# Strassen-like down blocks in another product order, attention scores two units at a time, and three accumulator banks in narrow stages

### What is the reference?

```python
for l in range(DEPTH):
    y = modulate(rmsnorm(h, norm_g[l, 0]), sh1, sc1)
    h = h + 0.5 * g1 * swiglu(y, ffn1_wg[l], ffn1_wu[l], ffn1_wd[l])
    y = modulate(rmsnorm(h, norm_g[l, 1]), sh2, sc2)
    u_a, v_a, q_b, k_b, v_b = split(y @ w_in[l])
    out_a = spatial_gating(u_a, v_a, ...)              # 4 heads of 128
    out_b = dilated_mixture(rope(q_b), rope(k_b), v_b) # 8 heads of 64, (window, dilation)
                                                       # (128,1), (512,4), (2048,16)
    h = h + g2 * (concatenate([out_a, out_b]) @ w_out[l])
    y = modulate(rmsnorm(h, norm_g[l, 2]), sh3, sc3)
    h = h + 0.5 * g3 * swiglu(y, ffn2_wg[l], ffn2_wu[l], ffn2_wd[l])
return rmsnorm(h, final_g)

def swiglu(y, w_gate, w_up, w_down):
    return (silu(y @ w_gate) * (y @ w_up)) @ w_down
```

### What does the change do?

The seven products run in the order 1, 2, 6, 5, 7, 3, 4 instead of 1, 2, 5, 6, 3, 7, 4, and the rotation of weight buffers (`FREED`) and the waits on single products follow it. In narrow stages gate, up and down products rotate through three banks (0 to 2) instead of four. The freed bank 3 takes the attention values (before: bank 6) and, near narrow stages, the sums of the norms (before: bank 7 always); scores of even units take banks 4 and 5, those of odd units 6 and 7, and the scores of two units are issued in one run. The table of positions is new in most of its entries.

```diff
-PROD = ((1, "a", (0, 0), 0), (2, "c", (0, 0), 1), (5, "d", (1, 1), 0), (6, "a", (0, 1), 0),
-        (3, "d", (0, 1), 1), (7, "a", (1, 1), 1), (4, "a", (1, 0), 1))
+PROD = ((1, "a", (0, 0), 0), (2, "c", (0, 0), 1), (6, "a", (0, 1), 0), (5, "d", (1, 1), 0),
+        (7, "a", (1, 1), 1), (3, "d", (0, 1), 1), (4, "a", (1, 0), 1))
...
-FREED = ("x", "11", "21", "s2", "12", "s3", "22")
+FREED = ("x", "11", "s2", "21", "s3", "12", "22")
...
 PLACE = {
-    ("gpsimd", "attention_norms"): {"K": -3000},
-    ("gpsimd", "conversions"): {"E": 7500, "G": 6000, "J": 300},
...
+    ("gpsimd", "attention_norms"): {"P": 6000},
+    ("gpsimd", "conversions"): {"E": 16500},
...
-        self.nt = len(tiles)
-        self.pairs = 3 if wide else 2
+        self.nt, self.wide = len(tiles), wide
...
     def bank(self, n, half):
-        return 2 * (n % self.pairs) + half
+        return 2 * (n % 3) + half if self.wide else (2 * n + half) % 3
...
     def bank(self, m, key):
         b = self.b0 + m
+        if not self.wide:
+            return (b + "acd".index(key)) % 3
         if key == "a":
             return b % 2
-        if not self.wide:
-            return 2 if key == "c" else 3
         return (2 if key == "c" else 3) + 2 * (b % 2)
...
+        narrow = [(stage[l][a].base, stage[l][b].end) for l in range(DEPTH) for a, b in (("E", "H"), ("J", "P"))]
+        for n in norms:
+            n.bank = 3 if any(lo <= n.tail() + 3000.0 < hi for lo, hi in narrow) else 7
...
             def norm_sums():
                 for n in norms:
...
-                    bank_free(7)
+                    bank_free(n.bank)
...
             def scores(at, u):
                 p, r, k = u // 24, (1, 4, 16)[u % 24 // 8], u % 8
-                bank_free(4)
-                bank_free(5)
+                b0 = 4 + 2 * (u % 2)
+                bank_free(b0)
+                bank_free(b0 + 1)
...
-                            mm = e.matmul(ps[:, 4 + h, c:c + 128], lhsT=ka, rhs=qa, start=True, stop=True)
+                            mm = e.matmul(ps[:, b0 + h, c:c + 128], lhsT=ka, rhs=qa, start=True, stop=True)
...
             def values(at, u):
...
-                bank_free(6)
+                bank_free(3)
...
             def attention(at):
                 for u in range(96):
                     yield at.at(u)
                     if u % 24 >= 2:
                         values(at, u - 2)
-                    scores(at, u)
+                    if u % 2 == 0:
+                        scores(at, u)
+                        scores(at, u + 1)
...
             def attention_exp():
                 for at in AT:
                     for u in range(96):
-                        yield at.at(u) + 1500.0
+                        yield at.at(u) + (1500.0 if u % 2 == 0 else 2600.0 - at.step)
```

More of the change, by code:

```diff
@@ new lines @@
+    ("gpsimd", "out_weights"): {"P": -6000},
[6 rows of a table added]
+    ("scalar", "silu_cond"): {"J": -2700},
[7 rows of a table added]
+    ("sync", "mixer_stores"): {"I": 1500},
[3 rows of a table added]
+    ("tensor", "attentions"): {"K": -1500},
+    ("tensor", "gatings"): {"D": -1500, "E": -1500, "I": 3000},
+    ("tensor", "main"): {"G": -600, "I": 1500, "J": -400, "K": 700, "L": 300, "N": 800, "O": -1500, "Q": -300, "Z": 3000},
+    ("tensor", "norm_sums"): {"E": -700, "Q": -1500},
+    ("vector", "attention_masks"): {"F": -3000, "K": 2200},
+    ("vector", "attention_sums"): {"J": 300},
@@ L90 @@
     ("vector", "cond_rows"): {"E": 1600, "J": 8200, "O": 1500},
[3 rows of a table removed]
[3 rows of a table added]
     ("vector", "mixer_gating"): {"D": -3000},
[L95 to L98, removed]
+    ("vector", "mixer_ropes"): {"I": 1500},
+    ("vector", "norm_scale"): {"A": -1500, "C": -1500, "D": -3000, "E": 1500, "I": -300, "N": 1800, "O": 600, "R": 3000},
@@ L99 @@
+    ("vector", "square_sums"): {"A": 300, "D": -700},
+    ("vector", "weight_sums"): {"A": -6000, "E": -9000, "G": -6000, "H": 800, "J": -9300, "K": 3400, "O": -6000, "P": 2300, "Q": 700},
 }
@@ L227, in __init__ @@
         self.square = [pos + step * kc for kc in range(KC)]
-        self.scaled, self.shared, self.ys = None, False, None
+        self.scaled, self.shared, self.ys, self.bank = None, False, None, 7
     def on_dve(self, kc):
@@ L648, in gu_free @@
                 d = s["F"] if g is s["G"] else s["K"]
-                k = 2 if sl in (4, 5, 0) else 3
+                k = 3 if sl in (4, 5, 0) else 2
                 return [(s_dn, d.product(3, k))], d.at(3, k) + DP + 500.0
@@ L699, in wp_free @@
                 return wp_free(d0, m0, "x")
-            k = {"11": 0, "21": 2, "22": 6, "s2": 3, "12": 4, "s3": 5}[was]
+            k = {"11": 0, "21": 3, "22": 6, "s2": 2, "12": 5, "s3": 4}[was]
             out = [(s_dn, d0.product(m0, k))]
@@ L737, in h_made @@
             c = d.pair.index(n.t)
-            return s_ev, d.product(kc // 2, ((1, 6), (4, 5))[c][kc % 2])
+            return s_ev, d.product(kc // 2, ((1, 6), (5, 4))[c][kc % 2])
         sum_plan = {}
@@ L754, in build_nc @@
                             prev = s["B"] if d is s["C"] else s["Q"]
-                            k = (2, 3, 0, 6)[x] if d is s["C"] else (1, 5, 0, 6)[x]
+                            k = (3, 2, 0, 6)[x] if d is s["C"] else (1, 5, 0, 6)[x]
                             free, p = (s_dn, prev.product(3, k)), max(p, prev.at(3, k + 1) + 500.0)
@@ L1562, in norm_sums @@
                     yield n.tail() + (1500.0 if n.fast else 3200.0 + 0.6 * n.late())
-                    bank_free(7)
+                    bank_free(n.bank)
                     pe.wait_ge(s_set, 3)
                     pe.wait_ge(s_sum, 7 * n.n + 7)
-                    e.matmul(ps[:, 7, :], lhsT=mean_bf, rhs=sbv, start=True, stop=True).then_inc(s_ns, 1)
-                    over[7] = (s_ln, n.n + 1)
+                    e.matmul(ps[:, n.bank, :], lhsT=mean_bf, rhs=sbv, start=True, stop=True).then_inc(s_ns, 1)
+                    over[n.bank] = (s_ln, n.n + 1)
             def out_stage(o):
@@ L1595, in scores @@
                             c = pc_ * 256 + b * 128
-                            mm = e.matmul(ps[:, 4 + h, c:c + 128], lhsT=ka, rhs=qa, start=True, stop=True)
+                            mm = e.matmul(ps[:, b0 + h, c:c + 128], lhsT=ka, rhs=qa, start=True, stop=True)
                 mm.then_inc(s_qk, 1)
-                over[4] = over[5] = (s_ex, 96 * at.a + u + 1)
+                over[b0] = over[b0 + 1] = (s_ex, 96 * at.a + u + 1)
             def values(at, u):
@@ L1609, in values @@
                         _, _, _, prev, i0, i1 = at.blk(r, k, b)
-                        o = (ps[:, 6, h * 256 + b * 128:h * 256 + b * 128 + 128] if r == 1 else
-                             cust(ps[:, 6, :], h * 256 + b * 8, [[16, 16], [1, 8]]))
+                        o = (ps[:, 3, h * 256 + b * 128:h * 256 + b * 128 + 128] if r == 1 else
+                             cust(ps[:, 3, :], h * 256 + b * 8, [[16, 16], [1, 8]]))
                         for pc_ in ((0, 1) if prev else (1,)):
@@ L1615, in values @@
                 mm.then_inc(s_pv, 1)
-                over[6] = at.evicted(u)
+                over[3] = at.evicted(u)
             def attention(at):
@@ L1729, in norm_steps @@
                             act.wait_ge(s_nu, 8 * p.n + 8)
-                    e.activation(out=rsv, in_=ps[:, 7, :], func=AF.Ln, bias=eps_sb).then_inc(s_ln, 1)
+                    e.activation(out=rsv, in_=ps[:, n.bank, :], func=AF.Ln, bias=eps_sb).then_inc(s_ln, 1)
                     act.wait_ge(s_ln, n.n + 1)
@@ L1825, in attention_exp @@
                         pv = at.pT[u % 3].rearrange("p h a b c -> p h (a b c)")[:, :, c0:512]
-                        e.activation(out=pv, in_=ps[:, 4:6, c0:512], func=AF.Exp, scale=0.125).then_inc(s_ex, 1)
+                        e.activation(out=pv, in_=ps[:, 4 + 2 * (u % 2):6 + 2 * (u % 2), c0:512], func=AF.Exp, scale=0.125).then_inc(s_ex, 1)
             def attention_copies():
@@ L1837, in attention_copies @@
                                 act.wait_ge(s_an, 32 * at.a + 8 * (p - 1) + 2 * c + 2)
-                            e.activation(out=at.acc[:, c, :, o_ * 256:o_ * 256 + 256], in_=ps[:, 6, :].rearrange("p (h c) -> p h c", h=2),
+                            e.activation(out=at.acc[:, c, :, o_ * 256:o_ * 256 + 256], in_=ps[:, 3, :].rearrange("p (h c) -> p h c", h=2),
                                          func=AF.Identity).then_inc(s_ac, 1)
@@ L2138, in attention_masks @@
                         c0 = 0 if at.prev(u) else 256
-                        yield at.at(u) + 3000.0
+                        yield at.at(u) + (3000.0 if u % 2 == 0 else 4000.0 - at.step)
                         dve.wait_ge(s_ex, 96 * at.a + u + 1)
@@ L2157, in attention_sums @@
                                     av = cust(acc, k // 2 * 1024 + 16 * (k % 2), [[512, 2], [32, 16], [1, 16]])
-                                    e.tensor_tensor(out=av, in0=ps[:, 6, :].rearrange("p (h x a) -> p h x a", h=2, x=16), in1=av,
```

(3 more changed lines are left out.)

### What did one profiled run look like?

One profiled execution on the slowest core, in us unless ns is written; L12 is line 12 of the kernel. 1 busy time (PEld: TensorE's weight loads), 2 busy tenths in 40 slices (PEclk: granted clock), 3 DMA queues, 4 the chain that ended last, 5 costly groups with the idle time before them and its releaser, 6 DMA issues.

```text
span 5106.6 us, 79415 instructions; the slowest of 8 cores (5059.8 to 5106.6 us)
## 1 busy us (share of the span) xinstructions
PE 4725.8 (93%) x25622; PEld 2211.4 (43%) x25622; DVE 3029.2 (59%) x4849; ACT 2050.5 (40%) x3055; POOL 1027.0 (20%) x838
## 2 busy tenths in 40 slices
PE   3999889998999999999899998999989999989997
PEld 1444334443444454444344443444434454534443
DVE  5556657665556655666743566566555565555554
ACT  4111656362554353411221127654636553525311
POOL 0000441111540111300200015312135200122101
PEclk9999999999999999999999999999999999999999
DMA  7987667756557654855743275556484545284314
GB/s 207 176 169 198 191 172 214 196 137 176 171 177 218 179 149 124 263 167 140 229 122 66 70 228 173 152 143 184 110 222 165 156 117 172 87 239 141 138 65 144
DMA packets 391538, 835.65 MB, mean 164 GB/s; under 512 B 151104, under 2 KB 184256, under 8 KB 387008
## 3 DMA queue, kind: packets, MB, share of 16 engines
q1 hardware_dynamic: 371056, 742.09, 46.7%
q0 software_dynamic: 20080, 88.48, 11.4%
HBM read 752.20 MB, written 234.88 MB: 193 GB/s over the span
## 4 chain that ended last, share of the span: by engine, by line
PE 66%; DMA 9%; DVE 7%; ACT 6%; issue 5%; POOL 4%; SPq 2%; DVEq 0%; ACTq 0%; POOLq 0%
PE ps L1450 43%; PE ps L1499 12%; PE ps L1512 3%; PE ps L1613 3%; POOL arena L1370 2%; PE ps L1596 2%; DMA hS<-arena 2%; PE ps L1577 2%; DMA qS<-arena 2%; DMA arena<-wdS 1%; DVE arena L2050 1%; DVE arena L1927 1%; PE ps L1645 1%; ACT L1853 1%; POOL arena L1394 1%
## 5 line engine op out<-in xcount | busy, mean ns | idle before, releaser
L1450 PE MATMUL ps<-arena 128*128 128x512 bf16 x11264 | 2523.6, 381 | 88.0 <-ACT arena L1746 61.2
L1450 PEld LDWEIGHTS ps<-arena 128*128 128x128 bf16 x11264 | 1076.7, 98 | 1379.7 <-issue 122.7
L1499 PE MATMUL ps<-arena 128*128 128x512 bf16 x4620 | 1042.6, 384 | 116.6 <-DVE arena L2050 86.7
L1937 DVE SCALAR_TENSOR_TENSOR arena<-arena,ps 128x512 f32<-128x512 f32 x704 | 482.6, 685 | 700.8 <-ACT arena L1757 699.2
L1757 ACT ACTIVATE arena<-ps 128x512 f32<-128x512 f32 x704 | 420.1, 598 | 1183.1 <-PE ps L1450 1145.3
L1499 PEld LDWEIGHTS ps<-arena 128*128 128x128 bf16 x4620 | 445.9, 99 | 691.0 <-issue 189.3
L1370 POOL TENSOR_TENSOR arena<-arena 128x512 f32<-128x512 f32 (+1 forms) x326 | 443.3, 1360 | 1306.5 <-ACT arena L1720 1265.4
L1720 ACT ACTIVATE arena<-arena 128x512 f32<-128x512 f32 x448 | 272.9, 626 | 870.0 <-DVE arena L2050 394.1
L1512 PE MATMUL ps<-arena 128*128 128x512 bf16 x2560 | 582.6, 387 | 17.5 <-ACT arena L1796 9.2
L1953 DVE TENSOR_TENSOR arena<-ps,arena 128x512 bf16<-128x512 f32 x704 | 485.2, 689 | 158.4 <-PE ps L1450 138.4
L2050 DVE SCALAR_TENSOR_TENSOR arena<-ps,arena 128x512 f32<-128x512 f32 x420 | 313.8, 749 | 393.5 <-PE ps L1499 355.8
(11 more groups left out here) (74 smaller groups left out, 2714.5 us busy)
## 6 DMA issues: line engine op xcount, KB each, us to landing
arena<-wguS SPq DMA_DIRECT2D x242, 512.0 KB, 5.2
arena<-hS SPq DMA_DIRECT2D x180, 512.0 KB, 9.3
arena<-wdS SPq DMA_DIRECT2D x240, 352.0 KB, 5.1
arena<-ada_w SPq DMA_DIRECT2D x144, 512.0 KB, 6.8
hS<-arena SPq DMA_DIRECT2D x176, 256.0 KB, 5.1
hS<-arena SPq DMA_DIRECT2D x88, 512.0 KB, 5.4
arena<-hS SPq DMA_DIRECT2D x136, 256.0 KB, 5.1
wguS<-wgu POOLq DMA_DIRECT2D x66, 512.0 KB, 7.2
```

Source lines behind the costliest of these rows:

```text
L1450: mm = e.matmul(ps[:, b, :], lhsT=w[:, half, kc, :], rhs=yv[t % 4][:, kc, :], start=(kc == 0), stop=(kc == KC - 1))
L1499: mm = e.matmul(ps[:, b, :], lhsT=w[:, i, :], rhs=rhs[q][i], start=(first and i == 0), stop=(i == FH - 1), skip_group_check=not first)
L1937: e.scalar_tensor_tensor(out=sg, in0=sg, scalar=1.0, in1=ps[:, g.bank(n, 0), :], op0=ALU.add, op1=ALU.mult).then_inc(s_silu, 1)
```

### How fast was the old version?

| | |
|---|---|
| time, median of 3 | 5114.62 us (lowest 5114.19) |
| the profiled execution's own time | 5108.13 us |
| its span on the slowest core | 5106.6 us |
| spans of the 8 cores | 5059.8 to 5106.6 us |
| granted TensorE clock, mean by core | 0.982 to 0.986 |
| TensorE matmul busy | 4725.8 us, 93% of the span |
| VectorE busy | 3029.2 us, 59% |
| ScalarE busy | 2050.5 us, 40% |
| GpSimd busy | 1027.0 us, 20% |
| DMA | 835.65 MB, mean 164 GB/s |

### Faster or slower?

Faster: a run takes 1.1% less time than it did.

The changed kernel takes 5071.79 us (median of 5 runs, 5052.09 to 5432.26). Runs in which a die shows a lower granted clock (here 5270.69 and 5432.26 us) are left out of every comparison of whole times, and cores with a stretch at 0.81, such as cores 0 and 1 of the profiled execution with 163 us each, out of the means of stages. The three runs that are left took 5052.09, 5058.01 and 5071.79 us, against 5114.19 and 5114.62 us of the kernel before: the ratio is 0.989, 95% interval 0.9857 to 0.9924, so about 56 us are gone, which is faster by less than 2%. The forecast gain was 75 us.

The account below looks back on a forecast made before the run. TensorE, busy for 93% of the span, was taken to bound the kernel. The terms summed as 5114.6 - 60 - 30 + 15, about 5040 us, range 4990 to 5095 us.

Parts of the forecast that it names:

- the eviction stall: Down blocks: product 4 no longer waits for VectorE to add product 7, 1.00 us in each of 60 chunks; 60 us off.
- the table of positions: Positions of work across the kernel: no price in any profile row, so no term in the sum; it only widens the range.
- The pairs: Score matmuls: one run of sixteen instead of two of eight, 0.19 us for each of 192 pairs; 30 us off.
- The three banks: Narrow stages: banks must be emptied sooner, so more waits for VectorE, also for norm sums sharing a bank; 15 us added.
- The strongest rival: Eight narrow gate stages: in-order VectorE, loaded by attention work, empties three banks too late; costs 176 us, ending about 5200 us.

### Why was the prediction right in direction and wrong in its largest term?

**The main cause.** The kernel gets faster because the new order of the seven products and the new table of positions act together in the down blocks and around them. The order without the table took 5101.33 us at best beside 5101.26 us, the table without the order 0.9999 of the time before (0.9986 to 1.0012), both together 5049.03 us beside 5101.26 us, about 1% less. The paired scores and the three banks cancel: the whole change is at 0.989 (0.9857 to 0.9924), about where order and table stand.

**The step that failed** is "I take off 60 us" for the eviction stall, as a term of its own, with the table of positions set aside as something without a price. By itself this term measured nothing: 5101.33 us with the new order alone, beside 5101.26 us. The mechanism was right as far as it went: product 4 no longer waits for the adding of product 7, the stop of 1.00 us in every seven products is gone, and TensorE's wait for the adding in down stages fell from 73 to 16 us on core 1 and from 76 to 27 us as a mean of six cores. But the same swap puts products 6 and 7 one place earlier, and with them the sums that they read. With the old positions VectorE had not formed them: on core 1 the waits for the two groups of sums rose from 2.5 and 0.5 us to 13.9 and 12.0 us, all of it at the head of a block.

What this did differs by stage. In the seven wide down stages (no attention beside them, accumulators in six banks) the new order alone does save 18 us. In the eight narrow ones TensorE stands still as long as before (66 and 68 us), because waits for sums, and 10 us more of waiting for weights to land, take the place of the waits for the adding. More of it stands at the head of a block, right behind other stops, and there the granted clock is lower (0.87 instead of 0.93 over 23 us of one block): the time at half clock (1.2 GHz) in these stages rose from 22 to 55 us, and they got 12 us longer. So in the narrow stages the wait that was removed inside the block came back at its head. The new positions move the sums ahead of other VectorE work; with only the three threads that feed the down blocks taken from the new table the time fell to 5076.72 us. With order and table together the down stages take 1130 instead of 1170 us, 40 of the 60 us that were forecast. In the changed kernel they take 1106 us, but that includes the banks, with which part of the stop at the head of a block moved into the gate stage ahead of it.

**The pairs** were forecast at 30 us. A run of sixteen takes 0.57 us, not 0.51 us as extrapolated, against 0.32 to 0.35 us for eight, but they are worth 24 us by the times (0.9937 without pairing, 0.989 with it, intervals that overlap a little) and 30 us in the narrow gate stages. This term held within its error.

**The three banks** were forecast at 15 us. Their wait alone was mis-sized: gate products wait for VectorE 48.6 us instead of 11.7 us, 37 us more, and the narrow gate stages take 1627 instead of 1595 us before the pairing gives 30 us back. Not forecast at all was the return: with two pairs of banks for the scores their wait of 27.6 us for the exponential goes. The net price, some 20 us by the times and 9 us in the sum of the stages, is near the forecast only because a larger loss met this return.

**The strongest rival** (three banks don't suffice, 0.5 us for each of 352 pairs of products, 176 us) named the right place and wrong engine. VectorE isn't late by its own load: it waits for the tanh, and ScalarE is busy with the attention norms' logarithms and with loads of activation tables, 1.28 us each. With these logarithms replaced by copies, the wait fell to 14.4 us, the narrow gate stages to 1533 us and the kernel's time by a further 78 us, to 0.9737 of the time before.

The Trainium skill ("ScalarE: Activation LUTs", "What ACT_TABLE_LOAD costs") gives 1283 ns for a load, which this trace shows (1283 ns), and a drain of 1380 ns more per switch, which it doesn't: here the load starts 0.02 us after the activation ahead of it has ended, and the next begins 0.02 us after the load.

**The sum.** The stages' means fall by 66 us (5013 to 4947), the measured times by 56 us, the forecast was 75 us, and the time lies inside the range of 4990 to 5095 us. That the size came out near is luck: the largest term is nothing by itself, and a part of the change that had been left without a price made it good.

### What carries over to other kernels?

When a swap in a fixed order takes a wait out, list what else moved forward with it: each operand that is read earlier has a producer, and an in-order engine must be told to make it earlier, or the wait comes back at the head of the block. Changes of order and changes of nominal positions are tested as a two by two table, since each alone can measure nothing. Before giving up an accumulator bank, follow the bank's release back through every engine to the last queue in it; here it was ScalarE's table loads more than VectorE's own work that set how long a bank is held (a wait of 47.4 us with them, 14.4 us without).

### What was not expected of the hardware?

In the eight narrow down stages the new order alone left TensorE's idle time as it was (66 and 68 us, means of six cores), with more of it at the head of a block (36 instead of 27 us). Yet the time at half clock (1.2 GHz) rose from 22 us (17 to 34 by core) to 55 us (34 to 82), and the stages got 12 us longer. Where the stops stand thus cost time beyond their length. A run of eight 64-row score matmuls holds TensorE 0.32 to 0.35 us and one of sixteen 0.57 us, so that by estimate about 0.1 us of each run doesn't depend on its length. In the changed kernel 52 table loads for the norms and 72 for the tanh come to 159 us of ScalarE, an engine that is busy for 40% of the span, and the 102 of them that went with the logarithms were worth more time (78 us) than the whole change (56 us).
